# Score products of the second block issued tile by tile, each behind its own exponential

## What was changed

The two loops of a step's score products change places, and the single wait for both exponentials of the step before becomes one wait for each tile. Before, the order was 512 keys of tile 0, 512 keys of tile 1, the 16 meta keys of tile 0, those of tile 1. After, it is wait, both parts of tile 0, wait, both parts of tile 1.

```diff
-                eng.wait_ge(e2_ready, 2 * t) if t else None
                 keys = 0 if u < PAIRS_A else 1 + u - PAIRS_A
-                for part in (slice(0, T), slice(T, TM)):
-                    for i in range(2):
+                for i in range(2):
+                    if t:
+                        eng.wait_ge(e2_ready, 2 * t - 1 + i)
+                    for part in (slice(0, T), slice(T, TM)):
                         rows = slice(64 * i, 64 * i + 64)
                         metas_first = i == 1 and u < PAIRS_A
                         at = part.start if not metas_first else 0 if part.start else META
```

## The computation

```python
def gqa_block(q):                               # A: two heads of 64 make a pair
    sc = jnp.einsum('bqkgd,blkd->bkgql', qg, ka).astype(jnp.float32) * scale
    p = jax.nn.softmax(sc, axis=-1).astype(va.dtype)
    return jnp.einsum('bkgql,blkd->bqkgd', p, va).reshape(...)
def diff_block(q):                              # B: two softmaxes make one head of 128
    sc = jnp.einsum('bqhjd,blhjd->bhjql', q, kb).astype(jnp.float32) * scale
    p = jax.nn.softmax(sc, axis=-1)
    w = (p[:, :, 0] - lam * p[:, :, 1]).astype(vb.dtype)
    return rms_norm(jnp.einsum('bhql,blhe->bqhe', w, vb), subln_g) * (1.0 - lam_init)
```

## The kernel as it stood

| what | value |
|---|---|
| median of three runs | 2412.85 us (2407.68 to 2413.14) |
| the profiled execution: its own time, its span | 2402.32 us, 2400.5 us |
| TensorE, VectorE, ScalarE, GpSimd busy, whole span | 96%, 44%, 25%, 61% |
| attention of this block | about 1831.6 to 1975 us |
| TensorE busy in it, 1840 to 1860, granted clock | 16.20 of 20.00 us, 0.85 |
| TensorE busy in it, 1860 to 1880, granted clock | 16.55 of 20.00 us, 1.00 |
| TensorE busy in it, 1945 to 1965, granted clock | 15.72 of 20.00 us, 0.84 |
| score products L1998, 1832 to 1975 | TensorE idle before them for ScalarE's L946: 32.2 us |
| meta transposes of one unit, L2028 x4 | 0.60 us |
| first exponential of a step (from 1854.69), its row-sum read | 0.69 us, then 0.20 us from 1855.28 |

### Profiler output for the unedited kernel

The page is one execution under the profiler, slowest core; times in us unless marked ns, Lnnn a source line. Parts: engine busy times, 40 slices in busy tenths (PEclk is TensorE's granted clock), DMA queues, the critical chain, the costliest instruction groups (busy, mean ns, idle before and its releaser), DMA issues.

```text
span 2400.5 us, 30516 instructions
## 1 busy us (share of the span) xinstructions
PE 2292.5 (96%) x10971; PEld 1837.0 (77%) x10971; DVE 1046.7 (44%) x1623; ACT 609.2 (25%) x1060; POOL 1463.4 (61%) x1452
## 2 busy tenths in 40 slices
PE   5999999999999999998999999999998779999999
PEld 4676788788888896667878888888885437888887
DVE  7685763542331147759635323211482552322300
ACT  3323323321110023243242211110333452211100
POOL 5554655776766755546648766667582216766663
PEclk9999999999999999999999999999999999999999
DMA  3321232522222233212334222323321002233332
GB/s 144 104 79 53 84 93 84 162 97 97 96 96 97 97 104 106 71 59 83 92 110 142 97 96 96 96 93 98 122 98 44 1 0 71 92 98 98 96 98 79
DMA packets 68628, 217.35 MB, mean 91 GB/s; under 512 B 8368, under 2 KB 8496, under 8 KB 68400
## 3 DMA queue, kind: packets, MB, share of 16 engines
q1 hardware_dynamic: 52640, 187.72, 24.4%
q10 hardware_dynamic: 15888, 28.21, 3.3%
HBM read 195.93 MB, written 10.49 MB: 86 GB/s over the span
## 4 chain that ended last, share of the span: by engine, by line
PE 88%; DVE 5%; ACT 4%; issue 1%; POOL 1%; DMA 1%; ACTq 0%; SPq 0%; POOLq 0%; DVEq 0%
PE ps L1549 77%; PE ps L1834 2%; PE ps L1998 2%; ACT pe L946 2%; DVE small L1221 1%; PE ps L1740 1%; PE ps L1780 1%; DVE b_sb L1399 1%; PE ps L1765 1%; PE ps L2047 1%; PE ps L1721 1%; PE ps L1793 1%; PE ps L1877 1%; DMA w_raw<-wst 1%; PE ps L2055 1%
## 5 line engine op out<-in xcount | busy, mean ns | idle before, releaser
L511 POOL TENSOR_TENSOR w_lo<-w_raw,w_hi 128x512 fp32r<-128x512 f32 x700 | 945.9, 1351 | 58.4
L508 POOL TENSOR_SCALAR w_hi<-w_raw 128x512 fp32r<-128x512 f32 x700 | 496.5, 709 | 717.9 <-DMA w_raw<-wst 675.2
L1549 PE MATMUL ps<-h_hi,w_lo 128*128 128x512 f32 (+1 forms) x2048 | 805.8, 393 | 34.9 <-POOL w_lo L511 8.9
L1549 PE MATMUL ps<-h_hi,w_hi 128*128 128x512 f32 (+1 forms) x2048 | 786.9, 384 | 0.0
L1549 PE MATMUL ps<-h_lo,w_hi 128*128 128x512 f32 (+1 forms) x2048 | 786.9, 384 | 0.0
L1549 PEld LDWEIGHTS ps<-h_hi,w_lo 128*128 128x128 f32 x2048 | 388.4, 190 | 140.6 <-issue 37.3
L1549 PEld LDWEIGHTS ps<-h_lo,w_hi 128*128 128x128 f32 x2048 | 388.1, 190 | 78.1 <-issue 6.2
L1549 PEld LDWEIGHTS ps<-h_hi,w_hi 128*128 128x128 f32 x2048 | 388.2, 190 | 76.4
L1549 PE MATMUL ps<-a_hi,w_lo 128*128 128x512 f32 (+1 forms) x572 | 213.7, 374 | 0.0
L1549 PE MATMUL ps<-a_hi,w_hi 128*128 128x512 f32 (+1 forms) x572 | 213.2, 373 | 0.0
L1549 PE MATMUL ps<-a_lo,w_hi 128*128 128x512 f32 (+1 forms) x572 | 213.2, 373 | 0.0
(11 more groups left out here) (278 smaller groups left out, 2598.7 us busy)
## 6 DMA issues: line engine op xcount, KB each, us to landing
w_raw<-wst SPq DMA_DIRECT2D x350, 512.0 KB, 3.5
rot<-raw ACTq DMA_DIRECT2D x70, 128.0 KB, 2.1
gates<-gt ACTq DMA_DIRECT2D x32, 256.0 KB, 4.1
stage<-gates ACTq DMA_DIRECT2D x32, 256.0 KB, 3.1
x_sb<-xin SPq DMA_DIRECT2D x4, 512.0 KB, 7.9
out<-x_sb SPq DMA_DIRECT2D x8, 256.0 KB, 4.4
kc<-cst ACTq DMA_DIRECT2D x1, 1056.0 KB, 4.9
kc<-cst ACTq DMA_DIRECT2D x1, 481.0 KB, 5.0
```

Of the source, the lines that this page charges most:

```text
L508: eng.tensor_scalar(w_hi[s][:, part], w_raw[s][:, part], 1.0, 1.0, ALU.mult, ALU.mult)\
L511: eng.tensor_tensor(w_lo[s][:, part], w_raw[s][:, part], w_hi[s][:, part].bitcast(F32), ALU.subtract)\
L1549: m = eng.matmul(o, w, x, start=first and i == 0, stop=final and i == 2)
```

## Forecast, written ahead of the run

Plain steps were taken as bound by a ring of engine waits, steps with the values by TensorE. 4 us lost in A, 3 gained in B and 3 lost at low clock gave +4 us: 2417 us, range 2404 to 2427.

## On the chip

Run time stayed within half a per cent, down by 0.43%.

| | median | runs | ratio to before, 95% interval |
|---|---|---|---|
| before (first comparison) | 2409.55 us | 7 | |
| with the change | 2398.48 us | 7 | 0.9957 (0.9941 to 0.9974) |
| before (comparison with the repeat) | 2407.33 us | 15 | |
| the change once more | 2396.52 us | 6 | 0.995 (0.9933 to 0.9966) |

The change makes the kernel faster by about 10 to 12 us. Forecast was 2417 us. The profiled execution of the change took 2402.37 us (span 2400.6 us), that of before 2402.32 us (span 2400.5 us): two single executions that hide the gain. They have to be read stretch by stretch. The forecast stood on a median of 2412.85 us from three executions of before; the seven here have 2409.55.

What follows compares the result with a forecast made beforehand.

Steps and rivals of the forecast that it cites:

- the ring alone: Attention steps without the values: the loop of engine waits, 3.55 us before, would come to about 2.75 without the second exponential.
- issued tile by tile they no longer: Score products of a step: in tile order the two tiles stop running side by side, 2.3 us against 1.26 to 1.31.
- two terms of the sum: Losses: about 1 us in each of four units of A; around 0.5 us in each of some seven low-clock steps.
- The third term: Units of B, with half the transposes, gain about 0.7 us each, 3 us in the sum.
- +4 us: Whole kernel: 4 us lost in A, 3 gained in B, 3 lost at the low clock.
- the way to the other side: Score products: tile 1's start under tile 0's, both 1.9 us, 20 plain steps 0.6 shorter, 2401 us; faster by over 0.3%: 0.17.

## Looking back

### Why the prediction was wrong

**Main cause of the outcome.** The kernel got 10 to 12 us faster (0.9957, and 0.995 when timed again), where 4 us slower was forecast. Tile 0's score products, and with them its maximum and its next exponential, no longer wait for tile 1's exponential, and the eight records of a step still run side by side. That is the cause of the 6 to 7 us by which the traces show this attention shorter; the rest is taken up at the end of this section. At full clock a unit of four steps shrinks from 17.53 to 16.16 us in A and from 17.09 to 15.72 in the first full unit of B. It takes both halves of the change: tile order with one common wait gave 0.9993 of the time before (0.9983 to 1.0002), the split wait in the old order 0.999 (0.9979 to 1.0002), neither told apart from no change. With both halves in the units of A alone it was 0.9978, in those of B alone 0.9974.

**Right: what bounds the attention and what the change takes out.** The forecast said that the plain steps run in a ring of products, one maximum and two exponentials of 3.55 us, and that the second exponential leaves it. The chain of waits after shows one exponential, 0.80 us, where both took 1.48. The 2.75 us forecast for the ring alone were nearly reached in the first step after a values product (1865.10 to 1867.90, 2.80 us). The next step takes 2.96: there tile 0's exponential (1870.78) and TensorE's own list with the transposes (1870.86) end almost together. The one with the meta transposes takes 3.37, and TensorE's list alone sets it.

**Wrong: "issued tile by tile they no longer" run side by side, 2.3 us for both.** This is the step that failed, and it turned the sign. With tile order and one wait the eight records of a step (two for each tile's 512 keys, two for its 16) still took 1.19 to 1.26 us, and 2.33 at the lower clock against up to 2.37 before. With it fall two terms of the sum, 4 us lost in A and 3 us lost in steps at the lower clock. In the two traces of the change the part up to A's last values product is 7.6 and 6.5 us shorter than before. The third term, 3 us gained in B, did not show as such either: what follows is 1.4 us longer in the one and 0.6 shorter in the other. The trace of the change shows how the tiles still run side by side. Its weight loads where both tiles may start at once, and where tile 1 still waits (timeline, TensorE's loads):

```profile
1865.02 0.31 PEld L1999 LDWEIGHTS ps<-kab,qab 64*128 64x128 f32 x4 [0.17 <-issue]
1865.56 0.20 PEld L1999 LDWEIGHTS ps<-kab,qab 64*128 64x128 f32 x2 [0.23 <-issue]
```

```profile
1867.90 0.29 PEld L1999 LDWEIGHTS ps<-kab,qab 64*128 64x128 f32 x2 [0.83 <-ACT pe L946]
```

Four loads in the first 0.31 us are two for each tile; a tile alone starts with two. By the single records, the first ones of the two tiles' 512-key products start 0.014 us apart, though two meta records and a second 512-key record of tile 0 stand between them in the program. The two tiles lie in different halves of the partitions, and work for one half did not hold up the other. The forecast read side by side running as a property of neighbours in the program; nothing in the rows before showed that. Nor does it hold for TensorE here, across the two halves, that every engine works through its own list in order, as the description of the kernel before has it. The Trainium skill, TensorE: Matmul & The Clock Gate, section "The mechanism", says that weight loads overlap running matmuls only where the row groups differ, but that matmuls keep program order in start and end. The overlap agrees. The order of starts does not, by these 0.014 us against the 0.53 us at which tile 0's own second record follows; here the measurement decides. The order of ends agrees as far as signals show it: with the split wait in the old order, tile 0's maximum started 1.86 us after the start of its products instead of 1.29, at the time when tile 1's 512-key product, ahead of tile 0's meta product in the program, was done. Two such delays of 0.57 us come to the 1.14 us by which a unit of A was longer there (17.30 us) than with the whole change (16.16); the split wait alone kept 0.23 us of the gain.

**Wrong: the cost of running in turn.** Made real by a wait of tile 1 on tile 0's end, it was no +4 us: the kernel took 2440.35 us, 33 above before. At full clock a pair took 2.56 us where 2.3 was forecast, and a unit of A 19.32 where 18.5 was. Four such units would cost 7 us over the 17.53 before, by an estimate from these two figures. Most of the 36.7 us by which the attention grew lies in the stretches at the lower clock: granted 0.53 over 40 us, with pairs of up to 4.75 us. Why the clock stayed low there is not shown.

**Wrong: the weight put on the way to the other side.** The strongest counter-case was stated as tile 1's product starting under tile 0's, 1.9 us for both, 2401 us. That is what happened (1.93 and 1.91 us in the chain, 2398.48 us), and a time faster by over 0.3% had been given 0.17. That its 2401 us come so near is in part luck: it took 12 us off a median of 2412.85, and the traces bear out 6 to 7.

**What stays open.** In the traces the attention is 6 to 7 us shorter (149.4 and 148.4 against 155.5), the timed runs say 10 to 12. With the change in B alone the timed gain was 6.3 us and the attention's only 2.4 (153.1). Eight units at 1.37 us would be 11 us; in the profiles the second unit of B gives part of it back at the lower clock (19.8 to 20.0 us against 19.0). The mean granted clock that each timed execution lists narrows the gap. Over the 40 timed executions of the kernel before in the two later comparisons, a clock lower by 0.001 went with a time longer by about 2 us. When the change was timed again it had a mean clock of 0.9863, before 0.9848, and the mean times differ by 10.3 us; the clock accounts for about 3 us of that, and about 7 are left, as in the traces. With the change in B alone (0.9867, 6.0 us) about 2 are left, near the attention's 2.4. These are estimates from a fit, not an experiment. The profiled execution of before was a quick one, 2402.32 us at 0.987, which is why the spans show no gain. Whether the change itself brings the higher mean clock, or these executions happened to have it, is not shown.

### What to carry to other kernels

Where two tiles take turns in one ring of engines, release and issue each behind its own predecessor, and put all of a tile's products ahead of the other tile's: here a signal that stood behind the other tile's work came with that work. Before pricing a new issue order as a loss of side by side running, ask whether the tiles use different halves of the array, and test the order alone; it is one edit. When a change is worth 0.4%, compare stretches of the traces, since spans of single executions here scattered by more than that.

### What the runs showed of the hardware

- Two chains of TensorE products in different halves of the partitions overlapped although they were not issued alternately: eight records in 1.19 us against 2.56 us kept apart.
- Signals followed program order across the halves: tile 0's came 0.57 us later (1.86 against 1.29 us) when tile 1's 512-key product stood ahead of its last product.
- In the kernel with the two tiles kept apart by an added wait, TensorE was busy 38.79 of 40 us and was granted 0.53 of its clock; later in the same kernel it was busy 52.21 of 54 us and was granted 1.00. Busy time in the records did not foretell the clock.
- The time of the whole kernel goes with its mean granted clock: over 40 executions of one kernel, 0.001 lower went with about 2 us longer, as much as a fifth of the gain measured here.
- The same code ahead of the attention took 1830.0 to 1840.2 us in eight executions, the code behind it 413.5 to 413.6 us.
